# TensorE's order in an expert loop: the next tokens turned ahead of the gated rows instead of behind them

## The chip, the core and the metric

The kernel runs on one core of a Trainium2 chip. The metric is the device time of one execution in microseconds (us), lower is better. Three executions before the change gave a median of 3324.0 us, from 3318.94 to 3326.96.

## The reference, cut to what matters

The whole program is two transformer blocks over 512 tokens of width 1024 in fp32. The change touches only the routed experts of the last stage:

```python
def swiglu_2(t, w_gu, w_dn):
    g, u = jnp.split(t @ w_gu, 2, axis=-1)
    return (jax.nn.silu(g) * u) @ w_dn

def routed_experts(t, top_i, top_w, w_gu, w_dn):
    # each token goes to 8 of 64 experts; the assignments are sorted by expert
    # and each expert's segment is padded to blocks of 128 rows
    ...
    def one_block(args):
        rb, e = args
        return swiglu_2(t_pad[rb], w_gu[e], w_dn[e]).astype(jnp.float32)
    ys = lax.map(one_block, (rows.reshape(n_blk, EXPERT_BLOCK), blk_expert)).reshape(P, D)
    out = jnp.zeros((T + 1, D), jnp.float32).at[rows].add(ys * wts[:, None])
    return out[:T]
```

A block is thus 128 gathered rows of one expert: [128 x 1024] times [1024 x 512] (gate and up), silu(gate) * up, then [128 x 256] times [256 x 1024] (down). With the inputs used there are 72 blocks.

## The kernel before, in words

The program is written by hand for each engine: every engine has its own list of instructions, carries them out in its written order, and waits on semaphores. Nothing reorders them. The 72 expert blocks are handled by a loop whose pass does two blocks, s = 0 and 1, and which exists on every engine (`more_n` is 34 here).

For one block the stations are these, with the names used below:

- **GpSimd (POOL)** gathers the block's 128 token rows from memory into `xg[s]` (`sq_buf` or `tmp_buf`, L2179) and later scatters the finished rows from `o_sb` (`stage_buf`) to `slot_rows` (L2190). Its index entries are cast at L2173.
- **TensorE (PE), `turn_tokens`** (L1451): eight 128x128 transposes of `xg` into banks 0 and 1 of `ps`. ScalarE (ACT) copies the upper part to `xgt_hi` (`w_hi`, L2014), VectorE (DVE) subtracts to get `xgt_lo` (`w_lo`, L2873). Every product is made of three fp32r products (high by high, high by low, low by high: `three`, L880 to L882).
- **SyncE (SP)** loads the expert's weights as three pieces of 1 MB: gate/up halves 0 and 1 into `big` or `h_buf`, down into `s_buf` (L717). Each load is issued when DVE has split the piece that lay there. ACT copies each piece to a high part (`raw_part` L2010, into `hid`), DVE subtracts the low part (L2863) and counts `raw_parted[j]`.
- **PE, `gate_up`**: 24 matmuls of 512 columns (`ps<-hid,w_hi`). ACT makes silu (L2018), DVE multiplies gate by up into `hid_b` (`sil_buf`, L2869) and counts `hid`.
- **PE, `turn_hidden`** (L1470): two 128x128 transposes of those gated rows into bank 3. ACT copies the upper part (`hidden_high`, L2034), DVE the lower (L2892).
- **PE, `down`**: 12 matmuls of 512 columns (`ps<-hid`). It waits for `hts` (the hidden rows' lower part), for `raw_parted[2]` (the down weights split) and for `oev` (its output banks copied out). ACT copies the result out (`evacuate`, L2041).

In the loop before, PE goes for each half: `turn_tokens(s)` of block 2i+s+2, `gate_up(1-s)` of block 2i+s+1, `down(s)` of block 2i+s, `turn_hidden(1-s)` of block 2i+s+1. ACT goes: `hidden_high`, `tokens`, the high part of the down weights, the high part of gate/up half 0, `silu`, the high part of half 1, `evacuate`:

```python
for s in range(2):
    hidden_high(s, i)
    tokens(s, i * 2 + (s + 3))
    raw_part(s, 2, i * 16 + 16, (bk["dn"], i * 2 + (s + 1)))
    raw_part(s, 0, i * 16 + 32, (bk["gua"], i * 2 + (s + 2)))
    silu(1 - s, i * 2 + (s + 2))
    raw_part(s, 1, i * 16 + 32, (bk["gu"], i * 2 + (s + 2)))
    evacuate(s, i, first)
```

DVE goes: the low part of the hidden rows, of the tokens, of the down weights, the product of gate and up, then the low parts of halves 0 and 1.

Of the kernel before, what the change touches and what calls it, by code (L numbers as in the profile page):

```python
# [129 lines left out]
def block_kernel(nc, dr, out, stop_at=None):  # L130
    with ExitStack() as ctx:
# [6 lines left out]
        def tiles(ap, n):  # L138
            return ap.rearrange("p (a n) -> p a n", n=n)
# [103 lines left out]
        block = ctx.enter_context(nc.Block())  # L243
# [558 lines left out]
        def _(pe):  # L802
# [75 lines left out]
            def three(o, a_hi, a_lo, b_hi, b_lo, start, stop):  # L878

                nc.tensor.matmul(o, a_hi, b_hi, start=start, stop=False)  # L880
                nc.tensor.matmul(o, a_hi, b_lo, start=False, stop=False)  # L881
                return nc.tensor.matmul(o, a_lo, b_hi, start=False, stop=stop)  # L882
# [562 lines left out]
            def turn_tokens(s, n, landed):  # L1445

                pe.wait_ge(gathered[s], landed)
                if n is not None:
                    pe.wait_ge(bk["xt"], n)
                for k in range(KD):  # L1450
                    last = nc.tensor.transpose(ps[:, k // 4, (k % 4) * P:(k % 4) * P + P], xg[s][:, k * P:k * P + P], eye[:, :])  # L1451
                last.then_inc(bk["tx"], 1)

            def gate_up(s, n, js=range(2)):

                pe.wait_ge(bk["xt"], n + 1)
                for j in js:
                    pe.wait_ge(raw_parted[j], n + 1)
                    wh, wl = tiles(raw_hi[j], T), tiles(raw_lo[j], T)
                    for kk in range(KD // 2):  # L1460
                        k = KD // 2 * j + kk
                        last = three(ps[:, 2, :], xgt_hi[s][:, k, :], xgt_lo[s][:, k, :], wh[:, kk, :], wl[:, kk, :],
                                     k == 0, k == KD - 1)
                    last.then_inc(bk["gua" if j == 0 else "gu"], 1)

            def turn_hidden(s, n):

                pe.wait_ge(bk["hid"], n + 1)
                for j in range(2):
                    last = nc.tensor.transpose(ps[:, 3, j * P:j * P + P], hid_b[s][:, j * P:j * P + P], eye[:, :])  # L1470
                last.then_inc(bk["ht"], 1)

            def shared_down(t, start):

                for j in range(2):
                    for k in range(2):
                        nc.tensor.matmul(ps[:, 2 * t + j, :], hb[k][:, t * P:t * P + P], sh_dn[j][:, k, :],
                                         start=(start and k == 0), stop=False)

            def routed():  # L1480
                more_n = pe.value_load(n_more[0:1, 0:1], min_val=MIN_BLOCKS // 2 - 2, max_val=MAX_BLOCKS // 2 - 2)
                pe.sem_inc(bk["dn"], 1)
                pe.sem_inc(bk["oev"], 2)
                gate_up(0, 0, range(1))
                turn_tokens(1, 1, 16)
                gate_up(0, 0, range(1, 2))
                turn_hidden(0, 0)

                def down(s, i, last=False):

                    pe.wait_ge(bk["hts"], i * 2 + (s + 1))
                    pe.wait_ge(raw_parted[2], i * 2 + (s + 1))
                    pe.wait_ge(bk["oev"], i * 2 + (s + 1))
                    wh, wl = (tiles(last_hi, D), tiles(last_lo, D)) if last else (tiles(raw_hi[2], D), tiles(raw_lo[2], D))
                    for n in range(2):
                        for j in range(2):
                            c = slice(n * T, (n + 1) * T)
                            done = three(ps[:, 4 + 2 * s + n, :], hid_t_hi[s][:, j, :], hid_t_lo[s][:, j, :],
                                         wh[:, j, c], wl[:, j, c], j == 0, j == 1)
                    done.then_inc(bk["dn"], 1)  # L1500

                with pe.Fori(0, more_n + 1) as i:
                    for s in range(2):
                        turn_tokens(s, i * 2 + (s + 2), i * 16 + 32)
                        gate_up(1 - s, i * 2 + (s + 1))
                        down(s, i)
                        turn_hidden(1 - s, i * 2 + (s + 1))
                gate_up(1, more_n * 2 + 3)
                down(0, more_n + 1)
                turn_hidden(1, more_n * 2 + 3)  # L1510
                pe.wait_ge(bk["xt"], more_n * 2 + 4)
                pe.wait_ge(moe["dn_in"], 32)
                shared_down(0, True)
                down(1, more_n + 1, last=True)

                def add(t, k):
                    for c in range(2):
                        done = nc.tensor.matmul(ps[:, 2 * t + c, :], eye_w[4 * t + PE_ROWS.index(k)], row[t, k][:, c * T:(c + 1) * T],  # L1518
                                                start=(k == 2 and t > 0), stop=(k == 7))
                    return done  # L1520

                pe.wait_ge(row_in[2], 64)
                for t in range(TT):
                    if t % 2 == 0:
                        pe.wait_ge(tab["scaled"], t // 2 + 1)
                    if t >= 2:
                        pe.wait_ge(bk["oev"], more_n * 2 + (3 + t))
                    add(t, 2).then_inc(fin["part"], 1)
                shared_down(1, False)
                for t in range(TT):  # L1530
                    if t >= 2:
                        shared_down(t, False)
                    pe.wait_ge(row_in[t], 64 + 32)
                    for k in LATE:
                        last = add(t, k)
                    last.then_inc(fin["mm"], 1)
# [10 lines left out]
            for st in STAGES:  # L1547
# [42 lines left out]
                elif st == "moe":  # L1590
                    token_major_h()
                    rows_of_gains()
                    router()
                    token_major_tokens()
                    U = u("shared")
                    pe.wait_ge(evac_done, U + 2)
                    pe.wait_ge(tab["tok_sb"], 2 + TT - 1)
                    expert_gu(U, 0, range(4))
                    ranks()
                    expert_gu(U, 0, range(4, KD))  # L1600
                    turn_blocks()
                    expert_gu(U, 1)
                    fill_table(0)
                    pe.wait_ge(tab["tok_sb"], 2 + TT)
                    expert_gu(U, 2, range(4))
                    fill_table(1)
                    fill_table(2)
                    fill_table(3)
                    expert_gu(U, 2, range(4, KD))
                    expert_gu(U, 3, range(6))  # L1610
                    pe.wait_ge(moe["sil_hid"], 1)
                    turn_tokens(0, None, 16)
                    expert_gu(U, 3, range(6, KD))
                    routed()
# [1617 lines left out]
```

## Time and profile before

| what | value |
|---|---|
| median of three executions | 3324.0 us (3318.94 to 3326.96) |
| the profiled execution's own time | 3329.74 us |
| its span, first to last instruction | 3327.9 us |
| PE matmul busy over the span | 3250.5 us, 98% |
| PE weight loads (PEld) | 2622.7 us, 79% |
| VectorE | 1925.3 us, 58% |
| ScalarE | 1720.2 us, 52% |
| GpSimd | 1339.2 us, 40% |
| expert loop, first to last in-loop `turn_hidden` | 2598.7 to 3258.8 us |
| in that loop: PE, DVE, ACT busy of 661 us | 656.7, 593.4, 557.0 us |
| in that loop: share of time the DMA engines are busy, rate | 0.99, 376 GB/s |
| TensorE's granted clock in that loop | 1.00 of full speed |

The profiled execution took 5.7 us more than the median of the three, and 1.8 us of its own time lie around the span. Busy times of matmuls overlap their neighbours, so a PE busy for all of a stretch can still stand still for tenths of a microsecond between matmuls.

### The profile page before, as it was taken

The numbers are of one execution on the slowest core, as the hardware profiler recorded it, in microseconds if no ns is written. First come the engines' busy times: TensorE is split into PE (matmuls) and PEld (weight loads), VectorE is DVE, ScalarE is ACT, GpSimd is POOL, SyncE is SP. The second block draws the span as 40 slices with busy tenths as digits, with TensorE's granted clock in tenths as the row PEclk, the third lists the DMA queues.
The fourth block names the chain that finished last, engine by engine and source line by source line (L and its number), as shares of the span: only waits on it lengthen the run. The fifth ranks groups of instructions, "written<-read, shape, count | busy, mean of one in ns | idle before, by whom it ended". The sixth has DMA issues, their size and how long they took to land.

```text
span 3327.9 us, 48518 instructions
## 1 busy us (share of the span) xinstructions
PE 3250.5 (98%) x16468; PEld 2622.7 (79%) x16468; DVE 1925.3 (58%) x2439; ACT 1720.2 (52%) x2077; POOL 1339.2 (40%) x675
## 2 busy tenths in 40 slices
PE   8999999999999999999999999999999999999997
PEld 7888887678888788888778888778766788887784
DVE  4335683663355433561473333456677899988897
ACT  5552334545533555321445542522453788888884
POOL 3444442044444344444234444434302444444441
PEclk9999999999999999999999999999999999999999
DMA  3224331022244222443422233223103999999997
GB/s 127 96 100 163 122 104 58 8 95 95 98 145 149 89 95 95 145 151 107 133 79 98 95 98 94 99 82 111 46 19 135 367 379 383 388 386 377 370 364 281
DMA packets 128451, 534.41 MB, mean 161 GB/s; under 512 B 24432, under 2 KB 24688, under 8 KB 100464
## 3 DMA queue, kind: packets, MB, share of 16 engines
q1 hardware_dynamic: 107488, 499.63, 42.5%
q0 software_dynamic: 20736, 33.60, 2.7%
q8 instruction: 51, 0.84, 0.1%
q14 instruction: 32, 0.26, 0.0%
q10 hardware_dynamic: 144, 0.08, 0.0%
HBM read 531.64 MB, written 41.94 MB: 172 GB/s over the span
## 4 chain that ended last, share of the span: by engine, by line
PE 50%; issue 33%; POOL 10%; DVE 3%; DMA 1%; ACT 1%; POOLq 0%; DVEq 0%; SPq 0%; ACTq 0%
PE ps L880 13%; PE ps L882 13%; PE ps L881 13%; POOL w_lo L2104 10%; PE ps L1451 2%; PE ps L1069 1%; PE ps L1094 1%; PE ps L1079 1%; PE ps L900 1%; PE ps L1543 1%; PE ps L1202 1%; PE ps L1240 1%; PE ps L1518 0%; DMA h_buf<-in_exp_gu 0%; PE ps L1470 0%
## 5 line engine op out<-in xcount | busy, mean ns | idle before, releaser
L2104 POOL TENSOR_TENSOR w_lo<-stage_buf,w_hi 128x1024 fp32r<-128x1024 f32 (+1 forms) x396 | 970.6, 2451 | 1478.0 <-ACT w_hi L1631 1477.9
L1631 ACT ACTIVATE w_hi<-stage_buf 128x1024 fp32r<-128x1024 f32 (+1 forms) x396 | 414.2, 1046 | 1178.8 <-PE ps L882 1125.6
L880 PE MATMUL ps<-x_hi,w_hi 128*128 128x512 f32 x1984 | 773.3, 390 | 4.5 <-POOL w_lo L2104 2.8
L882 PE MATMUL ps<-x_hi,w_lo 128*128 128x512 f32 x1984 | 772.0, 389 | 0.0
L881 PE MATMUL ps<-x_lo,w_hi 128*128 128x512 f32 x1984 | 771.9, 389 | 0.0
L880 PE MATMUL ps<-hid,w_hi 128*128 128x512 f32 x1312 | 518.5, 395 | 3.4 <-issue 1.7
L882 PE MATMUL ps<-hid,w_lo 128*128 128x512 f32 x1312 | 511.6, 390 | 0.0
L881 PE MATMUL ps<-hid,w_hi 128*128 128x512 f32 x1312 | 510.7, 389 | 0.0
L880 PEld LDWEIGHTS ps<-x_hi,w_hi 128*128 128x128 f32 x1984 | 372.4, 188 | 86.1 <-POOL w_lo L2104 4.9
L882 PEld LDWEIGHTS ps<-x_hi,w_lo 128*128 128x128 f32 x1984 | 372.4, 188 | 77.6
L881 PEld LDWEIGHTS ps<-x_lo,w_hi 128*128 128x128 f32 x1984 | 372.4, 188 | 76.9
L2368 DVE TENSOR_TENSOR sq_buf<-ps,stds 128x512 f32<-128x512 f32 x88 | 60.9, 692 | 400.9 <-PE ps L882 398.9
L880 PEld LDWEIGHTS ps<-hid,w_hi 128*128 128x128 f32 x1312 | 246.3, 188 | 56.5 <-issue 4.4
L882 PEld LDWEIGHTS ps<-hid,w_lo 128*128 128x128 f32 x1312 | 246.2, 188 | 52.9
L881 PEld LDWEIGHTS ps<-hid,w_hi 128*128 128x128 f32 x1312 | 246.6, 188 | 49.1
L2373 DVE TENSOR_TENSOR hid<-tmp_buf,hid 128x512 f32 x88 | 165.0, 1875 | 82.6 <-ACT hid L1722 82.6
L2173 POOL CAST mask<-mask 128x2 int32 (+2 forms) x77 | 71.5, 928 | 310.4 <-PE ps L1451 223.6
L2190 POOL DMA_INDIRECT slot_rows<-stage_buf,mask x72 | 181.4, 2520 | 24.8 <-issue 20.5
L2863 DVE TENSOR_TENSOR hid<-s_buf,hid 128x2048 fp32r<-128x2048 f32 x71 | 162.8, 2293 | 16.3 <-ACT hid L2010 15.4
L2863 DVE TENSOR_TENSOR hid<-h_buf,hid 128x2048 fp32r<-128x2048 f32 x72 | 161.9, 2285 | 1.2 <-ACT hid L2010 1.1
L2863 DVE TENSOR_TENSOR hid<-big,hid 128x2048 fp32r<-128x2048 f32 x72 | 161.7, 2284 | 1.2 <-issue 1.1
L2239 DVE TENSOR_TENSOR acc<-acc,sq_buf 128x512 f32<-128x512 f32 x64 | 152.4, 2381 | 2.2
(401 smaller groups left out, 4810.7 us busy)
## 6 DMA issues: line engine op xcount, KB each, us to landing
stage_buf<-in_gu SPq DMA_DIRECT2D x176, 512.0 KB, 3.2
big<-in_exp_gu SPq DMA_DIRECT2D x72, 1024.0 KB, 12.9
h_buf<-in_exp_gu SPq DMA_DIRECT2D x72, 1024.0 KB, 13.2
s_buf<-in_exp_dn SPq DMA_DIRECT2D x72, 1024.0 KB, 12.4
stage_buf<-in_down SPq DMA_DIRECT2D x64, 512.0 KB, 3.6
stage_buf<-in_down SPq DMA_DIRECT2D x32, 384.0 KB, 3.2
sil_buf<-in_ada SPq DMA_DIRECT2D x24, 512.0 KB, 4.1
tmp_buf<-in_ada SPq DMA_DIRECT2D x24, 512.0 KB, 4.2
```

The source lines that it names most:

```text
L880: nc.tensor.matmul(o, a_hi, b_hi, start=start, stop=False)
L881: nc.tensor.matmul(o, a_hi, b_lo, start=False, stop=False)
L882: return nc.tensor.matmul(o, a_lo, b_hi, start=False, stop=stop)
L1451: last = nc.tensor.transpose(ps[:, k // 4, (k % 4) * P:(k % 4) * P + P], xg[s][:, k * P:k * P + P], eye[:, :])
L1631: nc.scalar.activation(w_hi[s][:, 0:n], stage[s][:, 0:n], ACT.Copy).then_inc(upper_done, 1)
L2104: nc.gpsimd.tensor_tensor(w_lo[s][:, 0:n], stage[s][:, 0:n], w_hi[s][:, 0:n].bitcast(F32), ALU.subtract).then_inc(parted, 1)
L2173: nc.gpsimd.tensor_copy(idx[:, s, c0:c1], table[:, b, c0:c1]).then_inc(bk["staged"], 1)
L2190: nc.gpsimd.indirect_dma_start(out=dr["slots"].rearrange("t p k n -> (t p k) n"), out_offset=bass.IndirectOffsetOnAxis(ap=idx[:, at, 1:2], ...
L2239: link(nc.vector.tensor_tensor(acc[:, :], acc[:, :], sq[:, 0, :], ALU.add))
L2368: nc.vector.tensor_tensor(sq[:, 1, :], ps[:, 1, :], rstd[:, :], ALU.mult).then_inc(evac_done, 1)
L2373: nc.vector.tensor_tensor(hid_buf[:, bass.ds(i * T + NF * T, T)], tmp[:, 0, :], hid_buf[:, bass.ds(i * T, T)].bitcast(F32), ALU.subtract). ...
L2863: nc.vector.tensor_tensor(raw_lo[j], raw[s][j], raw_hi[j].bitcast(F32), ALU.subtract).then_inc(raw_parted[j], 1)
```

## The change

In the loop, the eight transposes of the next tokens move from behind `turn_hidden` to ahead of it: PE now goes `gate_up`, `down`, `turn_tokens`, `turn_hidden`. The tokens turned are those of the same block as before at that place. The block 2 tokens, which the first pass used to turn, are turned ahead of the loop. The loop makes one pass less (`more_n` instead of `more_n + 1`); its last pass is written out, and its second half turns no tokens, as there is no further block. No other engine's list changes.

```diff
                 gate_up(0, 0, range(1, 2))
+                turn_tokens(0, 2, 32)
                 turn_hidden(0, 0)
...
-                with pe.Fori(0, more_n + 1) as i:
+                def block(i, s, tokens=True):
+                    gate_up(1 - s, i * 2 + (s + 1))
+                    down(s, i)
+                    if tokens:
+                        turn_tokens(1 - s, i * 2 + (s + 3), i * 16 + (32 if s == 0 else 48))
+                    turn_hidden(1 - s, i * 2 + (s + 1))
+
+                with pe.Fori(0, more_n) as i:
                     for s in range(2):
-                        turn_tokens(s, i * 2 + (s + 2), i * 16 + 32)
-                        gate_up(1 - s, i * 2 + (s + 1))
-                        down(s, i)
-                        turn_hidden(1 - s, i * 2 + (s + 1))
+                        block(i, s)
+                block(more_n, 0)
+                block(more_n, 1, tokens=False)
                 gate_up(1, more_n * 2 + 3)
```

On PE inside the loop, between the last down matmul of a half and the first gate matmul of the next, the order before is this (`ps<-hid` is a down matmul, `ps<-hid,w_hi` one of gate/up, `sil_buf` holds the gated rows, `tmp_buf` the gathered tokens):

```order
L881 MATMUL ps<-hid 128x512
L882 MATMUL ps<-hid 128x512
L1470 MATMUL ps<-eye,sil_buf 128x128 x2
L1449 REGISTER_ALU
L1451 MATMUL ps<-eye,tmp_buf 128x128 x8
L880 MATMUL ps<-hid,w_hi 128x512
```

and in the changed kernel, at the same place:

```order
L881 MATMUL ps<-hid 128x512
L882 MATMUL ps<-hid 128x512
L1447 ISA
L1449 REGISTER_ALU
L1451 MATMUL ps<-eye,tmp_buf 128x128 x8
L1470 MATMUL ps<-eye,sil_buf 128x128 x2
L880 MATMUL ps<-hid,w_hi 128x512
```

The two transposes of the gated rows (L1470), which stood directly behind the down matmuls, now stand behind the eight of the tokens (L1451). The ten together stand where they stood.

Ahead of the loop and across its entry, PE's order before is this (`sq_buf` is the other token buffer, L1502 the loop):

```order
L882 MATMUL ps<-hid,w_lo 128x512
L1470 MATMUL ps<-eye,sil_buf 128x128 x2
L1502 UNCONDITIONAL_BRANCH
L1502 ISA
L1449 ISA
L1451 MATMUL ps<-eye,sq_buf 128x128 x8
L880 MATMUL ps<-hid,w_hi 128x512
```

and in the changed kernel (the loop is L1510 there):

```order
L882 MATMUL ps<-hid,w_lo 128x512
L1451 MATMUL ps<-eye,sq_buf 128x128 x8
L1470 MATMUL ps<-eye,sil_buf 128x128 x2
L1510 UNCONDITIONAL_BRANCH
L1510 ISA
L880 MATMUL ps<-hid,w_hi 128x512
```

The first such pair of groups is swapped too, and the loop's branch, which lay between the gated rows and the tokens, now lies behind both.

## Rows read from the trace of the kernel before

**Rows 1.** Busy time by stretch: us, each engine, PEclk, DMA share, GB/s.
```profile
2602.00:2858.00 256.00, 256.00 (x1245) 208.67 (x1244) 231.65 (x163) 216.89 (x190) 124.98 (x81) 1.00 0.99 379
2858.00:3110.00 252.00, 248.66 (x1200) 201.38 (x1199) 224.03 (x157) 211.50 (x183) 120.40 (x79) 1.00 1.00 383
```
**Rows 2.** Timeline of one block: start, us, engine, line, operands, [idle before <-releaser].
```profile
2901.73 0.39 PE L882 MATMUL ps<-hid 128*128 128x512 f32 x1
...
2901.96 0.38 PE L1470 MATMUL ps<-eye,sil_buf 128*128 128x128 f32 x2
...
2902.16 1.03 ACT L2041 ACTIVATE stage_buf<-ps 128x1024 f32<-128x1024 f32 x1 [0.65 <-PE ps L882]
2902.18 1.03 PE L1451 MATMUL ps<-eye,tmp_buf 128*128 128x128 f32 x8
...
2902.97 0.48 PE L880 MATMUL ps<-hid,w_hi 128*128 128x512 f32 x1
...
2903.09 0.38 ACT L2034 ACTIVATE hid<-ps 128x256 fp32r<-128x256 f32 x1
...
2903.35 1.04 ACT L2014 ACTIVATE w_hi<-ps 128x1024 fp32r<-128x1024 f32 x1
...
2903.64 0.90 POOL L2173 CAST mask<-mask 128x2 int32 x1 [3.74 <-PE ps L1451]
...
2904.25 1.93 ACT L2010 ACTIVATE hid<-s_buf 128x2048 fp32r<-128x2048 f32 x1
...
2906.22 2.29 DVE L2863 TENSOR_TENSOR hid<-s_buf,hid 128x2048 fp32r<-128x2048 f32 x1 [0.25 <-ACT hid L2010]
...
2908.58 0.19 PEld L880 LDWEIGHTS ps<-hid 128*128 128x128 f32 x1 [0.29 <-issue]
...
2911.44 0.38 PE L1470 MATMUL ps<-eye,sil_buf 128*128 128x128 f32 x2
...
2911.64 1.03 ACT L2041 ACTIVATE stage_buf<-ps 128x1024 f32<-128x1024 f32 x1 [0.62 <-PE ps L882]
2911.65 1.04 PE L1451 MATMUL ps<-eye,sq_buf 128*128 128x128 f32 x8
...
2912.56 0.38 ACT L2034 ACTIVATE hid<-ps 128x256 fp32r<-128x256 f32 x1
```
**Rows 3.** Line L1470 in the loop, and its first and last pair's timeline rows.
```profile
L1470 PE MATMUL ps<-eye,sil_buf x140: 270/270/271, 2598.7 to 3258.9; 128*128 128x128 f32 x140
```
```profile
2598.72 0.38 PE L1470 MATMUL ps<-eye,sil_buf 128*128 128x128 f32 x2
...
3258.76 0.38 PE L1470 MATMUL ps<-eye,sil_buf 128*128 128x128 f32 x2
```
**Rows 4.** What line L2041 (72 copies out) waited for: us, times.
```profile
  PE ps L882: 41.6, 58
```
**Rows 5.** DMA issues, stretch 2600 to 2650, then 3000 to 3100: median us to landing.
```profile
h_buf<-in_exp_gu SPq DMA_DIRECT2D x6, 1024.0 KB, 8.0
...
h_buf<-in_exp_gu SPq DMA_DIRECT2D x10, 1024.0 KB, 14.7
```
**Rows 6.** Timeline of ACT in a longer block.
```profile
3082.45 1.91 ACT L2010 ACTIVATE hid<-h_buf 128x2048 fp32r<-128x2048 f32 x1 [1.62 <-DMA h_buf<-in_exp_gu]
...
3087.21 1.01 ACT L2041 ACTIVATE stage_buf<-ps 128x1024 f32<-128x1024 f32 x1
```
**Rows 7.** Timeline at the loop's entry, and the last block's gated rows.
```profile
2587.76 0.44 PE L1470 MATMUL ps<-eye,sil_buf 128*128 128x128 f32 x2 [0.99 <-DVE sil_buf L2869]
2588.45 1.09 PE L1451 MATMUL ps<-eye,sq_buf 128*128 128x128 f32 x8 [0.25 <-DMA sq_buf<-tokens,mask]
...
2590.06 0.47 PE L880 MATMUL ps<-hid,w_hi 128*128 128x512 f32 x1 [0.52 <-DVE hid L2863]
...
2593.13 1.92 ACT L2010 ACTIVATE hid<-big 128x2048 fp32r<-128x2048 f32 x1 [0.71 <-PE ps L882]
...
3271.58 0.69 PE L1470 MATMUL ps<-eye,sil_buf 128*128 128x128 f32 x2 [3.90 <-DVE sil_buf L2869]
```

## Prediction

> **What bounds the loop now.** I read the page for the stages, then the busy times by stretch, then the timeline of single blocks, and last the waits and the DMA's landings. By the stretches everything looks like the bound at once: PE is busy 256.00 of 256 us and the DMA engines 0.99 to 1.00 of the time [rows 1]. The timeline tells them apart. PE does stand still once in each block: 0.29 us ahead of the first down weight load, put down to "issue" [rows 2]. That load starts at 2908.58, and VectorE's split of the down weights ends at 2906.22 + 2.29 = 2908.51: PE waits for `raw_parted[2]`. Followed back from there, each step starts as the one before ends: that split waited 0.25 us for ACT's copy of the same weights (2904.25 + 1.93 = 2906.18); the copy stands behind ACT's tokens (2903.35) and hidden rows (2903.09); those stand behind the copy out (2902.16 + 1.03), which waited 0.65 us for the last down matmul (2901.73 + 0.39 = 2902.12). So the loop is bound by a ring: down, copy out, hidden rows, tokens, down weights on ACT, the same on DVE, down. It takes 2911.64 - 2902.16 = 9.48 us (9.47 between the down's neighbours), and PE's own work is 0.29 us shorter, 9.18.
>
> The pairs of L1470 in the loop are 140 / 2 = 70, from 2598.72 to 3258.76: 660.04 us for 69 blocks [rows 3]. At 9.475 us they would take 653.8, so 6.3 us are blocks that ran longer. There ACT waits for a load (1.62 us for `h_buf`) and then copies out with no idle time ahead of it: ACT, not PE, was late [rows 6]. Loads take 8.0 us to land at the loop's start and 14.7 later [rows 5]: the DMA queue is falling behind.
>
> **The change, step by step.**
>
> The ten transposes stay between down and gate_up, so PE's work in a block is unchanged and gate_up starts where it did (2902.97) [rows 2]. What moves is who is released when. Now the gated rows start at 2901.96 and are done at 2901.96 + 0.38 = 2902.34, long before ACT ends its copy out; `hidden_high` starts at 2903.09 with no idle ahead of it. With the tokens first, the last of the ten transposes, which ends at 2902.18 + 1.03 = 2903.21, is one of the gated rows. ACT starts 0.04 us after such an end (2902.12 to 2902.16), so at 2903.25: 0.16 us later than 2903.09. In the next block it is 2911.65 + 1.04 + 0.04 = 2912.73 against 2912.56: 0.17 us [rows 2]. I take 0.165. The eight transposes cost more (0.87 us from 2902.18 on) than they look because they fall beside a copy that takes nearly as long; only the rest shows.
>
> `hidden_high` is in the ring, and nothing between it and the next down has slack on this path: tokens, down weights on ACT and on DVE follow back to back, and down already waits. So the 0.165 us goes into each block, and PE's stand before down grows from 0.29 to about 0.45. It holds for every half in which tokens are still turned, 69 of them: 69 x 0.165 = **+11.4 us**. Bounds: 69 x 0.16 = 11.0 and 69 x 0.18 = 12.4 if all halves are bound by PE; 58 of 72 copies out waited for PE now [rows 4], and the rest were late by themselves, so the low end is 58 x 0.16 = 9.3.
>
> Against it stand the 6.3 us of longer blocks. They come from the DMA, and a block of 9.64 us instead of 9.475 asks less of it. From 2858 to 3110 it moved 383 GB/s x 252 us = 96.5 MB for 1200 / 46 = 26.1 blocks (36 matmuls and 10 transposes each), 3.70 MB a block; at 9.64 us that is 384 GB/s, just what it gave. From 2602 to 2858 it is 379 x 256 / 27.1 = 3.58 MB, at 9.64 us 372 GB/s against the 379 that it moved [rows 1]. So the queue, which let landings grow from 8.0 to 14.7 us, keeps most of its cushion of 6.7 us, and the longer blocks should mostly vanish: **-6.3 us**, at the least 0.
>
> Tokens are turned 0.22 us earlier (2901.96 instead of 2902.18). GpSimd waits for them, but also for the copy out, which ends at 2903.19, 0.02 before the tokens end now; its cast at 2903.64 and the gather behind it gain 0.02 us at most [rows 2]. Worth nothing. No queue gets another order: SP's loads wait for DVE's splits, which keep their places.
>
> Loop entry: the tokens of block 2 now stand ahead of the gated rows, and they wait for a gather that landed just before 2588.45; the gated rows then end near 2589.8 instead of 2588.2. What follows was waiting anyway: gate_up starts at 2590.06 for a DVE split (0.52 us idle), and ACT idles 0.71 us before 2593.13, more than the some 0.5 us by which its row of copies is pushed [rows 7]. Zero; if that cover failed, up to 0.5 us. PE's own wait of 0.99 us there for the gated product goes, but gate_up behind it starts no earlier. The last block's wait of 3.90 us [rows 7] has no tokens to fill it, in either kernel. The written-out pass and one branch less: the branch lies between the gated rows and the tokens of `sq_buf` now, and it costs nothing visible (2911.44 to 2911.65, the same 0.21 to 0.22 us as 2901.96 to 2902.18 without one) [rows 2]; moved ahead of gate_up it has 0.45 us of cover per block besides.
>
> A page speaks on that last point. The Trainium skill (Runtime: NRT & Kernel Launch, Instruction fetch mechanics) says that a taken branch out of the fetched window stalls the engine and that unrolling avoids it. By it the unrolled tail would save something and the move could expose a stall; the rows show none to save, and by them the term is zero.
>
> **Sum.** Against the profiled execution: 3329.74 + 11.4 - 6.3 = 3334.8 us. It took 5.7 us more than the median of 3324.0. If executions differ by their longer blocks, the median one holds only 0.6 us of them and the change gives 3324.0 - 0.6 + 11.4 = 3334.8 too; if they differ by other things, it is 3324.0 + 5.1 = 3329.1. Between the two, nearer the first, as the longer blocks are what varies inside the trace: **3333 us, +0.27%**. Own range of this case: 3329 to 3336.
>
> **Rivals.**
>
> *The DMA sets the pace.* For it: share 1.00 in the middle third, landings of 14.7 us, ACT waiting for loads [rows 1, 5, 6]. Then the ring's extra 0.165 us vanishes into waits for loads that ACT would have anyway; at the most the 14 of 72 blocks not released by PE [rows 4] grow to most of them: from +0 to +4 us, 3324 to 3328. Against it: blocks come at 9.48 us with copies out that wait for PE in 58 of 72. Chance 0.2. The Trainium skill (Perfetto Trace Analysis, Identifying the Most-Contended Engine) says to judge the DMA not by occupancy but by throughput over 358 GB/s, with some 120% as a single core's ceiling. By that page 383 GB/s is 107% and not the bound, and the ring's whole 11.4 us would count; by the shares of rows 1 it is the bound.
>
> *The swap pays, slower becomes faster.* If the hidden rows' copy were really held by something else until about 2903.25 (its recorded start overlaps the copy out by 0.1 us) and the earlier tokens let gathers and later loads go 0.2 us sooner, the ring stays at 9.48 us and the longer blocks shrink: 3324.0 - 6.3 = 3317.7. It decides from the point where `hidden_high` begins less than 6.3 / 69 = 0.09 us later than now: there the shorter long blocks outweigh the ring. Against it: 0.04 us from end to start is what ACT shows when PE releases it [rows 2]. Chance 0.07.
>
> *A second ring closes.* The gated rows late by 0.9 us, and the branch just ahead of gate_up: if gate_up began more than 0.45 us later, PE would bind itself. Half a microsecond of stall in each of 34 passes, less the cover, or 0.1 us more in each half for a slower release: 69 x 0.27 = 18.6, less 6.3, plus 3324: 3336 to 3343. For it: the first matmul behind transposes does take 0.48 instead of 0.39 us [rows 2]. Chance 0.1.
>
> **Chances.** The forecast has 0.63, the rivals 0.2, 0.07 and 0.1. A measurement of this kernel tells about 0.2%, 6.6 us, from no change: the line is 3330.6. Of the forecast's 0.63 some 0.16 lies under it (the share where nearly all longer blocks come back in the timed runs), which with the first rival makes "same" 0.36; "slower" is 0.47 + 0.1 = 0.57; "faster" 0.07. The range that leaves 2 in 10 outside reaches down into the first rival and up into the last: 3324 to 3338.
>
> **What the changed profile would show.** Right: blocks of 9.63 to 9.65 us; `hidden_high` with an idle gap of 0.1 to 0.2 us released by PE L1470 in nearly every block, where there is none now; PE's stand before down near 0.45 us; loads landing in 9 to 13 us throughout and ACT's waits for them far fewer. Wrong: blocks still of 9.48 us with no such gap (second rival), or ACT's waits for loads in most blocks and the copy out without idle time (first rival), or gate_up's first weight load with idle time ahead of it (third). The single number most apt to break the forecast is how many of the 6.3 us of longer blocks are in the timed executions.

## The result, and the profile after

Ten executions of the changed kernel gave a median of 3332.4 us (3329.5 to 3336.7) against 3325.1 us (3318.9 to 3332.1) in ten of the kernel before beside them: so by the medians the change costs 7.3 us. The ratio on record is 1.0027, 95% interval 1.0018 to 1.0035: 9 us, from 6 to 12. The cost is thus known to some 3 us. The forecast was 3333 us, +0.27%.

The profiled execution took 3330.9 us, with a span of 3329.1. The busy times hardly differ. This is the first line of the changed kernel's page:

```profile
PE 3249.9 (98%) x16468; PEld 2618.7 (79%) x16468; DVE 1927.0 (58%) x2439; ACT 1723.7 (52%) x2077; POOL 1360.9 (41%) x675
```

The loop tells it. First and last in-loop pair of gated rows in the changed kernel's timeline, and the line's count there:

```profile
2596.53 0.38 PE L1470 MATMUL ps<-eye,sil_buf 128*128 128x128 f32 x2
...
3261.46 0.38 PE L1470 MATMUL ps<-eye,sil_buf 128*128 128x128 f32 x2
```

```profile
L1470 PE MATMUL ps<-eye,sil_buf x140: 270/273/273, 2596.5 to 3261.6; 128*128 128x128 f32 x140
```

That is 664.93 us for 69 blocks, 9.637 us each, against 660.04 and 9.566 [rows 3]. The two are not quite alike: in the changed kernel every pair but the last has the tokens ahead of it and so stands some 0.87 us later in its block. From the start of one pair to the next, 68 blocks take 9.63 to 9.67 us, 9.649 on average, and only the last, which turns no tokens, takes 8.78. None is longer. Before, most took 9.45 to 9.50, and eleven took up to 10.57. So an ordinary block is 0.174 us longer than the 9.475 us of before, 12.0 us over 69 blocks, and the 6.3 us of longer blocks are gone.

The whole span grew by only 1.2 us in these two executions. The stretch ahead of the first pair is 2.2 us shorter (2596.53 against 2598.72), and it differs by up to 8 us between the profiles of this case; the stretch behind the last pair is 1.5 us shorter (67.6 against 69.1 us).

One block of the changed kernel, which answers to [rows 2] (ScalarE's lines have moved by seven: L2048 copies out, L2041 the hidden rows, L2021 the tokens, L2017 the weights; L2870 is VectorE's split):

```profile
2904.16 0.39 PE L882 MATMUL ps<-hid 128*128 128x512 f32 x1
...
2904.39 1.03 PE L1451 MATMUL ps<-eye,tmp_buf 128*128 128x128 f32 x8
2904.59 1.03 ACT L2048 ACTIVATE stage_buf<-ps 128x1024 f32<-128x1024 f32 x1 [0.89 <-PE ps L882]
...
2905.26 0.38 PE L1470 MATMUL ps<-eye,sil_buf 128*128 128x128 f32 x2
2905.68 0.38 ACT L2041 ACTIVATE hid<-ps 128x256 fp32r<-128x256 f32 x1
...
2905.96 1.02 ACT L2021 ACTIVATE w_hi<-ps 128x1024 fp32r<-128x1024 f32 x1
...
2906.87 1.91 ACT L2017 ACTIVATE hid<-s_buf 128x2048 fp32r<-128x2048 f32 x1
...
2908.81 2.29 DVE L2870 TENSOR_TENSOR hid<-s_buf,hid 128x2048 fp32r<-128x2048 f32 x1 [0.58 <-ACT hid L2017]
```

```profile
2911.17 0.19 PEld L880 LDWEIGHTS ps<-hid 128*128 128x128 f32 x1 [0.46 <-issue]
```

The gated rows end at 2905.26 + 0.38 = 2905.64, and ScalarE starts on them at 2905.68: 1.09 us after the copy out began, where it was 0.93 (2903.09 - 2902.16) [rows 2]. The difference is 0.16 us. It goes on through the tokens, the weights and VectorE's split, where it is 0.16 to 0.19 us, and reaches the down products: their first weight load stands idle for 0.46 us where it was 0.29. VectorE now waits 0.58 us for ScalarE, where it was 0.25.

Waits of the changed kernel in the loop, for what held the copy out (engine and line waited for: us in total, times, longest), to be set against [rows 4]:

```profile
  PE ps L882: 63.0, 71
```

71 of 72 copies out now wait for TensorE, where 58 did. No copy of weights waits for a load any more in the loop; before, 48 copies of gate/up weights did, for 32.8 us in total. The stretches that answer to [rows 1]:

```profile
2602.00:2858.00 256.00, 253.98 (x1224) 204.91 (x1223) 228.07 (x160) 215.08 (x187) 130.57 (x80) 1.00 0.99 373
2858.00:3110.00 252.00, 250.06 (x1203) 201.81 (x1202) 224.54 (x159) 212.47 (x184) 129.50 (x79) 1.00 0.99 383
```

### The profile page after: what moved, and what is told of

The parts are those of the page before. It is cut to its first block, busy times and chain, and to the rows that moved or that the text cites. A ratio compares the mean times of both kernels' runs of the same rounds, so it can differ in the third digit from the quotient of the medians.

```text
span 3329.1 us, 48585 instructions
## 1 busy us (share of the span) xinstructions
PE 3249.9 (98%) x16468; PEld 2618.7 (79%) x16468; DVE 1927.0 (58%) x2439; ACT 1723.7 (52%) x2077; POOL 1360.9 (41%) x675
## 4 chain that ended last, share of the span: by engine, by line
issue 48%; PE 32%; POOL 15%; DVE 2%; DMA 1%; ACT 1%; POOLq 1%; DVEq 0%; SPq 0%; ACTq 0%
POOL w_lo L2111 15%; PE ps L880 8%; PE ps L882 8%; PE ps L881 8%; PE ps L1451 2%; PE ps L1550 1%; PE ps L1525 1%; PE ps L1240 1%; PE ps L1202 0%; PE ps L1470 0%; PE ps L1163 0%; PE ps L1155 0%; PE ps L1346 0%; POOLq L578 0%; PE ps L1477 0%
## 5 line engine op out<-in xcount | busy, mean ns | idle before, releaser
L2197 POOL DMA_INDIRECT slot_rows<-stage_buf,mask x72 | 206.5, 2868 | 24.8 <-issue 20.5
L2870 DVE TENSOR_TENSOR hid<-s_buf,hid 128x2048 fp32r<-128x2048 f32 x71 | 162.7, 2292 | 40.0 <-issue 20.7
L2870 DVE TENSOR_TENSOR hid<-big,hid 128x2048 fp32r<-128x2048 f32 x72 | 161.5, 2284 | 1.1 <-issue 1.1
L2870 DVE TENSOR_TENSOR hid<-h_buf,hid 128x2048 fp32r<-128x2048 f32 x72 | 161.5, 2284 | 0.0
```

The lines of the kernel that those rows point to most:

```text
L2197: nc.gpsimd.indirect_dma_start(out=dr["slots"].rearrange("t p k n -> (t p k) n"), out_offset=bass.IndirectOffsetOnAxis(ap=idx[:, at, 1:2], ...
L2870: nc.vector.tensor_tensor(raw_lo[j], raw[s][j], raw_hi[j].bitcast(F32), ALU.subtract).then_inc(raw_parted[j], 1)
```

## The experiments

All were timed in five rounds beside the kernel before, which gave 3322.6 to 3323.7 us in these sessions. "Against before" is the ratio with its 95% interval.

**1. The loop's new shape alone.** The changed kernel with the two groups of transposes swapped back, in the loop and ahead of it:

```diff
+                turn_hidden(0, 0)
                 turn_tokens(0, 2, 32)
-                turn_hidden(0, 0)
...
+                    turn_hidden(1 - s, i * 2 + (s + 1))
                     if tokens:
                         turn_tokens(1 - s, i * 2 + (s + 3), i * 16 + (32 if s == 0 else 48))
-                    turn_hidden(1 - s, i * 2 + (s + 1))
```

> The changed kernel with its rotated loop and its written-out last pass, but with the gated rows turned ahead of the tokens, as before. Ring theory: only the order of the two groups costs anything, so blocks of 9.475 us with some longer ones, no idle time before the copy of the hidden rows, and the time before the change, 3325 us (within 0.15%). Rival, the new shape of the loop (branch ahead of the gate products, more code) is what costs: 3332 us or part of the 7 us, and blocks above 9.5 us.

Measured: 3323.7 us, 1.000 (0.9991 to 1.001). Blocks of 9.45 to 9.49 us and longer ones up to 12.05, as before. The branch ahead of the gate products and the written-out pass cost nothing; all of the loss is the order of the two groups.

**2. The same order on every engine.** The changed kernel, with the tokens ahead of the hidden rows on ScalarE and VectorE too:

```diff
-                            hidden_high(s, i)
                             tokens(s, i * 2 + (s + 3))
+                            hidden_high(s, i)
...
-                        hidden_low(s, i)
                         tokens(s, i * 2 + (s + 3))
+                        hidden_low(s, i)
```

> TensorE as in the changed kernel; ScalarE and VectorE too take the tokens ahead of the hidden rows. Ring theory: the tokens' last transpose now ends 0.22 us earlier, at the time when ScalarE ends its copy out less 0.1, so the tokens' copy follows it without idle time, the hidden rows' copy finds its rows long there, and the ring is the same sum of copies as before the change: blocks of 9.475 us and 3325 us, long blocks back. Rival, TensorE itself is slower in this order (its weight loads, its waits): 3332 us, as in the changed kernel.

Measured: 3322.8 us, 0.9999 (0.999 to 1.0008). ScalarE in this run:

```profile
2702.15 1.03 ACT L2048 ACTIVATE stage_buf<-ps 128x1024 f32<-128x1024 f32 x1 [0.71 <-PE ps L882]
...
2703.07 1.02 ACT L2021 ACTIVATE w_hi<-ps 128x1024 fp32r<-128x1024 f32 x1
2703.97 0.39 ACT L2041 ACTIVATE hid<-ps 128x256 fp32r<-128x256 f32 x1
2704.24 1.93 ACT L2017 ACTIVATE hid<-s_buf 128x2048 fp32r<-128x2048 f32 x1
```

The tokens' copy starts 0.92 us after the copy out, and the down weights' 2.09 us after it, exactly as before (2904.25 - 2902.16). TensorE's order costs nothing once its reader takes the groups in the same order. Blocks are back at 9.45 to 9.49 us, and longer ones up to 10.73 are back too.

**3. Behind six of the eight.** The gated rows between the sixth and the seventh transpose of the tokens:

```diff
+                    landed = i * 16 + (32 if s == 0 else 48)
                     if tokens:
-                        turn_tokens(1 - s, i * 2 + (s + 3), i * 16 + (32 if s == 0 else 48))
+                        turn_tokens(1 - s, i * 2 + (s + 3), landed, range(6))
                     turn_hidden(1 - s, i * 2 + (s + 1))
+                    if tokens:
+                        turn_tokens(1 - s, None, landed, range(6, KD))
```

> The gated rows turned behind six of the eight transposes of the tokens, the last two behind them. Ring theory says that the cost is a threshold, not a slope: the gated rows then end at 2901.96 + 6 x 0.11 + 0.38 = 3.00, and with 0.04 us of release ScalarE could start at 3.04, before the 3.09 at which it starts anyway. So 9.475 us a block and 3325 us (0 of the 0.165 us). A theory in which each transpose put ahead costs its 0.11 us or a share of it gives three quarters of the loss: 3330.5 us and blocks of 9.60 us.

Measured: 3324.5 us, 1.0004 (0.9995 to 1.0013); blocks of 9.45 to 9.49 us outside the longer ones. TensorE and ScalarE in this run (L1472 are the gated rows, L1452 the tokens, L2053 the copy out, L2046 the hidden rows):

```profile
2708.18 0.82 PE L1452 MATMUL ps<-eye,tmp_buf 128*128 128x128 f32 x6
2708.38 1.03 ACT L2053 ACTIVATE stage_buf<-ps 128x1024 f32<-128x1024 f32 x1 [0.72 <-PE ps L882]
2708.84 0.38 PE L1472 MATMUL ps<-eye,sil_buf 128*128 128x128 f32 x2
2709.05 0.38 PE L1452 MATMUL ps<-eye,tmp_buf 128*128 128x128 f32 x2
2709.30 0.38 ACT L2046 ACTIVATE hid<-ps 128x256 fp32r<-128x256 f32 x1
```

The gated rows are done at 2709.22 and read at 2709.30, 0.92 us after the copy out began. Six transposes hide behind the copy out, so the last two are the whole cost of eight.

**4. Later still.** The gated rows behind the tokens and the first three gate matmuls (TensorE waits for the gated product ahead of the gate products, since these overwrite its bank):

```diff
+                if between is not None:
+                    pe.wait_ge(bk["hid"], n)
...
+                        if between is not None and k == 0:
+                            between()
...
-                    gate_up(1 - s, i * 2 + (s + 1))
+                    gate_up(1 - s, i * 2 + (s + 1), between=lambda: turn_hidden(s, i * 2 + s))
...
-                    turn_hidden(1 - s, i * 2 + (s + 1))
```

> The gated rows turned later still: behind the eight token transposes and the first three matmuls of the gate products (0.69 us). TensorE waits for the gated product where it did. Ring theory: the hidden rows' copy starts 0.165 + 0.69 = 0.85 us later than before the change, each block takes 10.32 to 10.35 us, 69 x 0.86 = 59 us more than 3321 (the time without long blocks): 3380 us. Rival, the DMA sets the pace or the extra time has slack somewhere: well under that, 3340 to 3360 us.

Measured: 3379.2 us, 1.0165 (1.0151 to 1.0179). The 69 blocks take 10.34 us on average and none is longer than 10.36. ScalarE waits for these rows openly (L1474 and L2043 are the gated rows and their copy):

```profile
2701.77 1.02 ACT L2050 ACTIVATE stage_buf<-ps 128x1024 f32<-128x1024 f32 x1 [1.57 <-PE ps L882]
...
2703.14 0.38 PE L1474 MATMUL ps<-eye,sil_buf 128*128 128x128 f32 x2
...
2703.56 0.38 ACT L2043 ACTIVATE hid<-ps 128x256 fp32r<-128x256 f32 x1 [0.76 <-PE ps L1474]
```

2703.56 - 2701.77 = 1.79 us against 0.93 before: 0.86 us, and 9.475 + 0.86 = 10.34. Past the threshold the delay counts in full in each block, here and in the changed kernel.

**5 and 6. Less for the DMA to do.** The kernel before, and the changed kernel, each with half of the down weights left out inside the loop:

```diff
-                        load_raw(e, s, 2)
+                        src = dr["exp_dn"][bass.ds(e, 1), :, :].rearrange("a p n -> p (a n)")
+                        sp.dma_start(raw[s][2][:, 0:RAW // 2], src[:, 0:RAW // 2]).then_inc(raw_in[s][2], 16)
```

> The kernel before, but inside the loop only the first half (512 KB) of each expert's down weights is loaded, so the down products of most blocks use stale weights. It takes some 14% off the DMA's work and changes nothing on TensorE, ScalarE or VectorE. Theory: the longer blocks are the DMA's, so all 69 blocks take 9.475 us and the time is 3332.4 - 11.4 = 3321 us, or up to 2 us less from the tail. Rival, the longer blocks come from something else (tables, GpSimd, the order of the semaphores): they stay, 3324 us.

> The changed kernel with the same half of the down weights left out. Theory: it had no longer blocks to lose, so it stays at 3332 us (less what the tail gains in the run before it in this list), and the distance to that run is the ring's full 69 x 0.165 = 11.4 us instead of the 7.3 us measured between the two full kernels. Rival, the DMA has no part in the difference: the distance stays at 7 us.

Measured: 3318.9 us, 0.9981 (0.9971 to 0.999), and 3330.1 us, 1.0018 (1.001 to 1.0027). The distance of the medians is 11.2 us, for 11.4 expected, and each ratio is good to some 3 us. Blocks take 9.45 to 9.49 us in the first and 9.66 to 9.67 in the second. The stretch of the first of the two that was full of longer blocks before:

```profile
2858.00:3110.00 252.00, 252.00 (x1228) 205.63 (x1227) 228.55 (x161) 213.64 (x187) 122.49 (x81) 1.00 0.93 334
```

Its share falls to 0.93 and all blocks there take 9.45 to 9.49 us. So without longer blocks on either side the swap costs 11.2 us, and in the full kernels 11.2 - 7.3 = 4 us of it come back. This 4 us is not clear of the noise of its two terms, and not all of it need be the longer blocks: the lighter loads also shorten what lies behind the loop's last pair, from 69.1 to 64.9 us in the kernel before and from 67.6 to 65.3 in the changed one, 1.9 us more in the first.

**7 and 8. The ring cut open.** ScalarE copies the down weights as soon as the down products end and only then copies out; VectorE follows. Once from the kernel before, once from the changed one:

```diff
                         for s in range(2):
+                            raw_part(s, 2, i * 16 + 16, (bk["dn"], i * 2 + (s + 1)))
+                            if s == 1:
+                                evacuate(0, i, first)
+                            elif not first:
+                                evacuate(1, i - 1, second)
                             hidden_high(s, i)
                             tokens(s, i * 2 + (s + 3))
-                            raw_part(s, 2, i * 16 + 16, (bk["dn"], i * 2 + (s + 1)))
...
-                            evacuate(s, i, first)
```

> The kernel before with the ring cut open: ScalarE copies the high part of the down weights as soon as the down products end, and only then copies out, the hidden rows and the tokens; VectorE too takes the down weights first. Ring theory: TensorE no longer stands before down, a block could take 9.18 us, and the DMA is next: 248.5 MB in the loop at 383 to 386 GB/s are 644 to 649 us instead of 660, so 3309 to 3314 us. Rival, VectorE (593 us busy of 661) or the earlier need of the down weights binds at the same place: 3322 us or worse.

> The changed kernel with the same cut of the ring. Ring theory: the hidden rows' copy no longer stands in the chain that sets the pace, so turning the gated rows last costs nothing: the same time as the run before it in this list within 1.5 us, 3309 to 3314 us. Rival, the late gated rows cost by themselves: 7 to 11 us more than that run.

Measured: 3311.1 us, 0.996 (0.9946 to 0.9974), and 3310.7 us, 0.9957 (0.9943 to 0.9971). With the ring open the two orders cost the same. The second of them in its timeline, L2017 <- `s_buf` being the down weights:

```profile
2707.31 1.03 PE L1451 MATMUL ps<-eye,tmp_buf 128*128 128x128 f32 x8
2707.57 1.92 ACT L2017 ACTIVATE hid<-s_buf 128x2048 fp32r<-128x2048 f32 x1 [0.59 <-PE ps L882]
...
2708.18 0.38 PE L1470 MATMUL ps<-eye,sil_buf 128*128 128x128 f32 x2
...
2709.39 1.01 ACT L2048 ACTIVATE stage_buf<-ps 128x1024 f32<-128x1024 f32 x1
2709.94 2.28 DVE L2875 TENSOR_TENSOR hid<-s_buf,hid 128x2048 fp32r<-128x2048 f32 x1
...
2710.29 0.38 ACT L2041 ACTIVATE hid<-ps 128x256 fp32r<-128x256 f32 x1
```

The gated rows end at 2708.56 and are read at 2710.29, 1.7 us later. The blocks take 9.31 us, all but one of 69 in the first kernel (9.89) and two in the second (up to 9.71; its last, without tokens, takes 8.44). TensorE no longer stands ahead of the down products: its first down matmul follows in 0.23 us like every other.

```profile
2713.66 0.39 PE L882 MATMUL ps<-hid,w_lo 128*128 128x512 f32 x1
2713.89 0.39 PE L880 MATMUL ps<-hid 128*128 128x512 f32 x1
2714.12 0.39 PE L881 MATMUL ps<-hid 128*128 128x512 f32 x1
```

The second kernel's stretches:

```profile
2602.00:2858.00 256.00, 256.00 (x1269) 214.73 (x1268) 233.14 (x166) 220.09 (x192) 100.85 (x83) 1.00 0.99 387
2858.00:3110.00 252.00, 252.00 (x1247) 211.28 (x1246) 229.96 (x163) 217.14 (x191) 100.36 (x81) 1.00 1.00 394
```

**9. Open ring and less for the DMA.** Experiment 8 with the edit of experiment 5:

> The changed kernel with the ring cut open and, besides, only half of the down weights loaded inside the loop (most blocks' down products use stale weights). Theory: with the ring open the DMA holds the blocks above TensorE's own 9.18 us; with less for it to do they come at 9.18 us, 69 x 0.29 = 20 us under 3321 less the tail's 2: 3297 to 3301 us. Rival, VectorE or ScalarE binds once the ring is open: blocks stay near 9.3 us and the time near 3308 us.

Measured: 3306.6 us, 0.9951 (0.9937 to 0.9964). The rival's number, but not by its cause: the blocks take 9.31 us, as without the lighter loads. The 9.18 us that I took for TensorE's own time was wrong (below). The 4 us under experiment 8 lie outside the steady blocks: the stretch behind the loop's last pair takes 66.4 us instead of 70.5.

**10. Late rows, open ring.** Experiment 4 with the edit of experiment 7:

> The ring cut open, and the gated rows turned behind the tokens and the first three gate matmuls, 0.85 us later than before the change. With the closed ring this cost 56 us. Theory: with the open ring ScalarE is at the down weights' copy (1.93 us) and the copy out (1.03 us) until nearly 3 us after down, and the gated rows are ready 1.9 us after it, so it costs nothing: 3309 to 3313 us. Rival, a late group of gated rows costs in itself, by TensorE's waits for the gated product ahead of the gate products: 3320 us or more.

Measured: 3311.9 us, 0.9966 (0.9954 to 0.9978), blocks of 9.32 us but for two (up to 9.88). Rows that cost 56 us in the closed ring cost nothing in the open one.

**11. Gather and scatter later: no answer.** Meant to explain why the DMA fell behind in the kernel before and not in the open ring.

```diff
                             evacuated(i * 2 + (s - 1))
+                            pool.wait_ge(bk["gua"], i * 2 + (s + 2))
+                            pool.sem_inc(bk["asked"], 1)
```

> The kernel before, with GpSimd's gather and scatter held until half of the gate products are done, some 2.5 us later than now and at the place in the block where they stand in the open-ring kernels, whose loads land in 8 to 11 us though their blocks are shorter. Theory: it is the place of these small transfers among the loads that made the DMA slow in the kernel before; loads land in under 11 us, no longer blocks, 3321 us. Rival, it is the earlier reuse of the down weights' buffer, or anything else of the open ring, that keeps the queue short: landings of 13 to 15 us and longer blocks as before, 3324 us.

Measured: 3643.2 us, 1.0971 (1.0956 to 1.0986). The count that GpSimd waits for is one block too high, so gather and scatter went out a whole block late instead of 2.5 us. This run's timeline:

```profile
2866.75 1.09 PE L1451 MATMUL ps<-eye,sq_buf 128*128 128x128 f32 x8 [2.26 <-DMA sq_buf<-tokens,mask]
...
2872.45 1.02 ACT L2041 ACTIVATE stage_buf<-ps 128x1024 f32<-128x1024 f32 x1 [8.80 <-DMA slot_rows<-stage_buf,mask]
```

TensorE waits for tokens and ScalarE for its output buffer. It says nothing on the question it was made for.

**12. A smaller cut.** The changed kernel with the down weights ahead of the tokens only, on ScalarE and on VectorE:

```diff
                             hidden_high(s, i)
-                            tokens(s, i * 2 + (s + 3))
                             raw_part(s, 2, i * 16 + 16, (bk["dn"], i * 2 + (s + 1)))
+                            tokens(s, i * 2 + (s + 3))
```

> The changed kernel with one smaller cut: on ScalarE and VectorE the down weights go ahead of the tokens only, behind the copy out and the hidden rows. The ring loses the tokens' 0.90 us and is 8.75 us long, under TensorE's own 9.31 us. Ring theory: blocks of 9.31 us and 3311 us, as with the full cut, although the hidden rows' copy is still 0.165 us late and still in the ring. Rival, the hidden rows' delay is paid wherever their copy is in the ring: 3311 + 11 us.

Measured: 3315.7 us, 0.998 (0.9971 to 0.9989). The ordinary blocks take 9.31 us, as the ring theory has it, with the late rows still in the ring. But longer blocks are back, up to 10.56 us, and this kernel's waits show why (engine and line waited for: us, times, longest):

```profile
ACT hid L2017 <- DMA h_buf<-in_exp_gu: 11.0, 16, 1.5
ACT hid L2017 <- DMA big<-in_exp_gu: 9.4, 14, 1.2
```

The full cut has no such wait. The best complete kernels here are those of experiments 7 and 8, 12 to 13 us faster than before.

## Why the prediction was right, step by step

**The ring as the bound: right.** Experiments 7, 8 and 12 shorten it at two places and the blocks fall from 9.475 to 9.31 us.

**0.165 us a block from the last transpose's end: right.** 0.16 us at ScalarE, and 11.2 us in all between experiments 5 and 6, for 11.4. By the blocks themselves it is slightly more, 0.174 us each and 12.0 us in all; the last 0.01 us a block are not explained. Experiments 3 and 4 give its form, a threshold and then the full slope, and experiment 1 excludes the loop's shape.

**-6.3 us from the longer blocks: right in the profile, not settled in the timed executions.** The slower pace removed every one of them, and experiment 5 shows that the DMA makes them. In the timed executions some 4 us came back, between the two readings that the forecast was put between, but by the intervals it could be anything from nothing to some 6 us, and up to 2 us of it may belong behind the loop. That the forecast fell within 2 us of the measured difference (9 us against 7.3) is in part luck: it chose a point between two readings that the rows could not tell apart.

**The loop's shape and the written-out pass at zero: right** by experiment 1. The term for GpSimd was not tested by itself.

**The entry and the tail at zero: not shown, and not so in the profile.** Experiment 1 keeps the old order at the entry. There the gate products start no later in the changed kernel, as predicted: 3.67 us after the start of the matmul ahead of the transposes in both (2582.13 to 2585.80, and 2586.39 to 2590.06). But in front of them TensorE now stands once for 1.28 us for the gather and once for 0.69 us, and then the granted clock falls. Two stretches at the entry of the kernel before, then the wait and the same two stretches in the changed kernel (the last three figures of a row are the granted clock, the DMA share and GB/s):

```profile
2584.00:2588.00 4.00, 3.01 (x15) 2.11 (x13) 1.94 (x3) 3.96 (x4) 1.19 (x2) 1.00 1.02 416
2588.00:2592.00 4.00, 3.23 (x19) 2.50 (x18) 4.00 (x2) 3.75 (x4) 1.44 (x2) 1.00 0.81 281
```

```profile
2583.80 1.09 PE L1451 MATMUL ps<-eye,sq_buf 128*128 128x128 f32 x8 [1.28 <-DMA sq_buf<-tokens,mask]
```

```profile
2584.00:2588.00 4.00, 3.31 (x16) 2.64 (x15) 4.00 (x3) 3.65 (x4) 2.09 (x2) 0.74 0.85 279
2588.00:2592.00 4.00, 4.00 (x16) 3.26 (x15) 3.51 (x3) 1.78 (x2) 0.73 (x1) 0.84 0.96 361
```

Eight matmuls follow each other in 0.42 to 0.47 us instead of 0.23, and from the first gate matmul to the first down matmul it takes 7.14 us instead of 5.82. The profiles of experiments 8 and 10 show the same fall, the other six with the tokens first do not, with waits just as long, and none of the five with the old order does. So the swap may cost 1.3 us at the entry in some executions; no run settles it. Against it stands the tail. The last block's wait, which the prediction left at 3.90 us in both kernels, is 1.10 us in the changed one (its row is below), and the whole stretch behind the loop's last pair is 1.5 us shorter. The two nearly cancel in these profiles, which the prediction had no reason to count on.

```profile
3271.30 0.44 PE L1470 MATMUL ps<-eye,sil_buf 128*128 128x128 f32 x2 [1.10 <-DVE sil_buf L2876]
```

**Mis-sized: TensorE's own block.** "PE's own work is 0.29 us shorter, 9.18" took the idle time of a weight load for idle time of the matmuls. These are the matmuls around it in the kernel before:

```profile
2908.32 0.39 PE L882 MATMUL ps<-hid,w_lo 128*128 128x512 f32 x1
2908.61 0.47 PE L880 MATMUL ps<-hid 128*128 128x512 f32 x1
2908.91 0.39 PE L881 MATMUL ps<-hid 128*128 128x512 f32 x1
2909.14 0.40 PE L882 MATMUL ps<-hid 128*128 128x512 f32 x1
```

Matmuls follow each other in 0.23 us; here two steps take 0.29 and 0.30, so 0.13 us are lost in these two and not 0.29. TensorE's own block is 9.31 us, as experiments 7 to 10 and 12 show, 0.165 us under the 9.475 of before. The third rival's cover was thus smaller than the 0.45 us given. It changed no term of the sum, but it made the expectation of experiment 9 wrong.

**Wrong as a sign to look for:** a gap of 0.1 to 0.2 us at the hidden rows' copy. The gap is 0.06 us (2905.68 after 2904.59 + 1.03), since consecutive copies overlap in the record by 0.1 us. The sign "loads landing in 9 to 13 us throughout" missed too, on the good side: taken from the issue of each weight load to the last update of its semaphore in the trace, they landed in some 8 us throughout, where it was 14 from 2860 to 3100 us before.

**Wrong as a ceiling:** "at 9.64 us that is 384 GB/s, just what it gave". Experiment 8 moved 394 GB/s in the same stretch, in shorter blocks, and no weight copy in the loop waited for a load. So 383 GB/s at a share of 1.00 was not the most that the DMA moves. The Trainium skill (Perfetto Trace Analysis, Identifying the Most-Contended Engine) calls the DMA's occupancy misleading and, under Roofline, puts a single core's practical ceiling near 120% of 358 GB/s; 394 is 110%, and these runs agree with it as far as they go. That the term came out fits a slower pace that gives the loads more time, whatever their limit; no run shows the limit itself.

**Open:** why loads took 14 us in the kernel before. From 2860 to 3100 us, their median time to landing, read as above, is 14.2 us there, some 8 in the changed kernel, 10 in experiments 7 and 8, and 13 in experiment 12. In experiment 8 it grows all the same, from 8 us at the loop's start to 12 from 3000 us on. Both a pace slower by 0.165 us and an earlier copy of the down weights in shorter blocks removed ScalarE's waits for them. The second also frees the buffer, and issues its next load, some 1.7 us earlier in the block, and it delays gather and scatter by some 2.4 us. Experiment 11 was to tell these apart and did not. Experiment 12 has the waits: it issues that load 0.7 us earlier, the gather 0.2 us later and the scatter 2.2 us later than the kernel before.

## What to carry to other kernels

When an engine looks 98% busy, follow its one small stand per block back through the other engines: if each step starts as the one before ends and the path comes back to the same engine, the ring is the likely bound, which a cut of it can test; work put ahead of a group that the ring reads then costs whatever does not fit beside the reader's own previous instruction. Put the groups in the order in which their reader takes them (here that took the whole loss back), or take the reader's critical copy out of the line (here that was worth 12 us where the reorder lost 7). Read a stand on the matmuls' own starts, not on the weight loads' idle time.

## What the runs showed of the hardware that was not expected

- A DMA share of 1.00 held at 383 GB/s (kernel before) and at 394 GB/s (experiment 8) in the same stretch of the same work.
- 0.03 us between two regimes: the changed kernel's blocks take either 9.63 or 9.66 us for many in a row. No run looked into it.
- The idle time shown ahead of a weight load (0.29 us before and 0.46 us in the changed kernel) is more than a block loses by it (9.475 - 9.31 = 0.165 us, and 9.65 - 9.31 = 0.34 us).
- At the loop's entry, behind waits of 1.28 and 0.69 us with ten transposes between them, the granted clock was 0.74 and then 0.84 over 4 us each in the changed kernel. Experiment 6, with waits of 1.33 and 0.64 us at the same place, kept 1.00.
- The issue of a scatter of 128 rows took GpSimd 2.64 us in the median before and 1.01 us in experiments 7 and 8, at another place in the block. No run looked into it.
